# RWKV branch of a hybrid trunk layer: next heads' preparation and last heads' norm placed inside each scan

**Profile.** How to read it: one execution, slowest core, us unless ns; L and a number is a source line. 1 busy time by engine, 2 the same in 40 slices (tenths; PEclk the granted TensorE clock), 3 DMA queues, 4 the chain that set the end, 5 groups by cost and what they waited for, 6 DMA issues and landing times. The chain is left out here.

```text
span 2651.8 us, 55433 instructions
## 1 busy us (share of the span) xinstructions
PE 2176.7 (82%) x24113; PEld 1756.8 (66%) x24113; DVE 1041.8 (39%) x2184; ACT 648.2 (24%) x1475; POOL 311.3 (12%) x358
## 2 busy tenths in 40 slices
PE   8878888888747769879779699689999379999950
PEld 8767777768746559759679499235455268887840
DVE  1555444234866264364454644431133200001036
ACT  2301111136544233333423423110011011111111
POOL 0000000004500111111111110311100300000011
PEclk9989888888978769779789799889999589999985
DMA  5222223213212200000000000023221089999954
GB/s 223 80 80 84 94 102 103 103 38 126 83 52 92 88 1 4 32 2 4 32 3 4 31 4 4 18 103 111 89 70 66 16 309 353 355 361 355 353 192 175
DMA packets 80573, 291.45 MB, mean 110 GB/s; under 512 B 7608, under 2 KB 36208, under 8 KB 68848
## 3 DMA queue, kind: packets, MB, share of 16 engines
q1 hardware_dynamic: 47184, 211.32, 21.9%
q0 software_dynamic: 11504, 42.00, 4.5%
q10 hardware_dynamic: 21680, 35.13, 3.9%
HBM read 237.05 MB, written 51.36 MB: 109 GB/s over the span
## 5 line engine op out<-in xcount | busy, mean ns | idle before, releaser
L2373 PEld LDWEIGHTS f_pab<-f_xt,f_w 128*128 128x128 f32 x2240 | 257.9, 193 | 17.4 <-issue 17.4
L2373 PE MATMUL f_pab<-f_xt,f_w 128*128 128x128 f32 x2240 | 258.2, 276 | 0.8 <-ACT f_xt L2403 0.8
L306 PE MATMUL b_ps<-b_h_hi,b_w_lo 128*128 128x512 f32 (+1 forms) x672 | 248.4, 370 | 9.6 <-DVE b_h_lo L378 8.3
L306 PE MATMUL b_ps<-b_h_lo,b_w_hi 128*128 128x512 f32 (+1 forms) x672 | 246.4, 367 | 0.0
L306 PE MATMUL b_ps<-b_h_hi,b_w_hi 128*128 128x512 f32 (+1 forms) x672 | 245.6, 365 | 0.0
L306 PEld LDWEIGHTS b_ps<-b_h_hi,b_w_lo 128*128 128x128 f32 x672 | 136.3, 203 | 27.4 <-issue 10.1
L306 PEld LDWEIGHTS b_ps<-b_h_lo,b_w_hi 128*128 128x128 f32 x672 | 136.3, 203 | 17.3
L306 PEld LDWEIGHTS b_ps<-b_h_hi,b_w_hi 128*128 128x128 f32 x672 | 135.8, 202 | 18.0
L1724 DVE TENSOR_TENSOR q_zz<-d_two_i,q_pn 128x128 f32<-128x128 f32 x400 | 99.9, 283 | 108.7 <-PE q_pn L1592 108.3
L1965 PE MATMUL e_pp<-y,e_wp 128*128 128x512 f32 (+1 forms) x384 | 137.7, 521 | 0.0
L2388 PE MATMUL f_po<-f_w,f_act 128*128 128x512 f32 x280 | 129.0, 603 | 3.8 <-issue 1.0
(11 more groups left out here) (365 smaller groups left out, 4371.2 us busy)
## 6 DMA issues: line engine op xcount, KB each, us to landing
f_w<-in_w SPq DMA_DIRECT2D x35, 2048.0 KB, 9.4
f_w<-in_w SPq DMA_DIRECT2D x35, 1024.0 KB, 9.8
ys_scratch<-f_out ACTq DMA_DIRECT2D x35, 512.0 KB, 8.8
b_wmod<-in_w_mod ACTq DMA_DIRECT2D x16, 1024.0 KB, 6.0
w_first<-in_w_in SPq DMA_DIRECT2D x14, 1024.0 KB, 4.7
sig_scratch<-b_stage POOLq DMA_DIRECT2D x20, 640.0 KB, 3.2
c_bc<-row_scratch SPq DMA_DIRECT2D x20, 512.0 KB, 3.8
a_wmod<-in_w_mod SPq DMA_DIRECT2D x4, 2048.0 KB, 14.7
```

The source lines that it names most:

```text
L306: mm = pe.matmul(ps[j % 2][:, n, 0:width], rounded(wt[:, j // 2, k, (j % 2) * P:(j % 2 + 1) * P]), rounded(ht[:, k, first:first + width]), ...
L2373: mm = pe.matmul(pab[:, b, w, f * P:(f + 1) * P], w13[:, b, w, k, f * P:(f + 1) * P], xt[:, b, k], start=(k == 0), stop=(k == KD - 1))
```

**Old kernel.**

| what | us |
|---|---|
| median of 3 runs (2652.66 to 2655.66) | 2654.4 |
| the profiled execution | 2653.55 |
| its span | 2651.8 |
| TensorE busy | 2176.7 (82%) |
| VectorE busy | 1041.8 (39%) |
| ScalarE busy | 648.2 (24%) |
| GpSimd busy | 311.3 (12%) |
| RWKV part, from the projection's first work to the norm's end | 742.4 to 1743.0 |

**Computes.**

```python
xr, xw, xk, xv, xi, xg = (xa + xx * p['rwkv_mu'][j] for j in range(6))
r = (xr @ p['rwkv_w_r']); k = (xk @ p['rwkv_w_k']); v = (xv @ p['rwkv_w_v'])
g = (jax.nn.sigmoid(xg @ p['rwkv_g1']) @ p['rwkv_g2'])
kk = (k * p['rwkv_k_k']); kk = kk / max(sqrt(sum(kk * kk)), 1e-12)          # per head
for d in range(2):                                                          # forward, backward
    w = -softplus(-(w0[d] + tanh(xw @ w1[d]) @ w2[d])) - 0.5
    decay = exp(-exp(w))
    a = sigmoid(a0[d] + (xi @ a1[d]) @ a2[d])
    kd = k * (1.0 + (a - 1.0) * k_a)
    y, S = rwkv7_scan(r, decay, kd, v, -kk, kk * a, S0[:, d], reverse=(d == 1))
    y_sum = y_sum + y
    bonus = bonus + sum(r * kd * r_k) * v                                   # per head
yn = head_norm(y_sum) * ln_g + ln_b
y = (yn + bonus) * g
```

**Change tried.** In `phase_b`, `partial` gets two halves: TensorE sums part n from half n mod 2, and `make_part(n)` waits for the sums of part n−2.

`phase_d_project` takes the jobs in the order w, i, r, k, v, g and does more. After w, and again after i, come eight rank products (four pairs, two directions), each with a sigmoid and a 640 KB store. After each chunk of k its squares are summed by 20 small matmuls; the inverse norms are spread by `spread` items and stored beside r and k. v is made with tokens on the partitions (`tokens`). After g come four gate products. The constants are made here too. There are four weight slots rather than two.

The preparation becomes a class `Operands`, in ten units of 256 tokens and one direction; the norm becomes a class `Norm` for one pair, on outputs with tokens on the partitions. `phase_d_first` prepares pair 0 alone. The scan of pair p then holds in its hand-written order the units of pair p+1 (`builds`) and the norm of pair p−1 (`norms`), and `phase_d_last` is the norm of pair 3. Operands have two buffers. The scan no longer transposes v (it loads v with tokens on the partitions, `vt`), `right_side` no longer waits for the transposes, and the outputs come with tokens on the partitions (`yt`). `phase_d_prepare`, `phase_d_constants` and `phase_head_norm("ya")` go.

```diff
-        partial = ctx.enter_context(nc.sbuf_tensor("b_partial", [P, 2, 256], F32))
+        partial = ctx.enter_context(nc.sbuf_tensor("b_partial", [P, 2, 2, 256], F32))
...
-                wait_reuse(dve, mod_summed, n)
+                half = n % 2
+                if n >= 2:
+                    dve.wait_ge(mod_summed, n - 1)
...
-    jobs = [("r", 0, 0, 4), ("w", 1, 12, 1), ("k", 2, 4, 4), ("i", 4, 13, 1), ("v", 3, 8, 4), ("g", 5, 14, 1)]
-    RING = 8
+    jobs = [("w", 1, 1), ("i", 4, 1), ("r", 0, 4), ("k", 2, 4), ("v", 3, 4), ("g", 5, 1)]
+    COLUMNS = [12, 13, 0, 1, 2, 3, 4, 5, 6, 7, 10, 11, 8, 9, 14]
+    RING, WSLOTS = 8, 4
+    work = [("proj", "w", 0, 0)]
+    work += [("rank", 0, p, d) for p in range(4) for d in range(2)]
+    work += [("proj", "i", 1, 1)]
+    work += [("rank", 1, p, d) for p in range(4) for d in range(2)]
+    work += [("proj", "r", 2, 2 + f) for f in range(4)]
+    work += [("proj", "k", 3, 6 + f) for f in range(4)]
+    work += [("tokens", "v", 4, g) for g in range(3)]
+    work += [("spread", 0), ("tokens", "v", 4, 3), ("spread", 1), ("tokens", "v", 4, 4), ("spread", 2), ("spread", 3)]
+    work += [("proj", "g", 5, 14)]
+    work += [("gate", p) for p in range(4)]
...
+                elif kind == "rank":
+                    _, which, p, d = item
+                    pe.wait_ge(loaded, 64)
+                    pe.wait_ge(read, chunk_item[which] + 1)
+                    rows = slice(64 * d, 64 * d + 64)
+                    for m, (first, width) in enumerate(BLOCKS):
+                        mm = pe.matmul(bank[:, m, 0:width], w2[rows, which, p * P:(p + 1) * P], hid[rows, which, first:first + width], start=True, stop=True)
...
+    def exps(self, act, k):
...
+        act.activation(self.eneg[:, k % 2], self.cum[:, k % 2], ACT.Exp, scale=-DECAY_C).then_inc(self.eneg_set, 1)
+        act.activation(self.epos[:, k % 2], self.cum[:, k % 2], ACT.Exp, scale=DECAY_C).then_inc(self.epos_set, 1)
...
+    def r_side(self, engine, k):
+        self.wait_rkn(engine, k // 2)
+        engine.wait_ge(self.eneg_set, k + 1)
+        engine.tensor_tensor(self.out(self.ar, k, 1), self.chunked(self.rkn[:, k // 2 % 2, 0]), self.chunked(self.eneg[:, k % 2]), ALU.mult).then_inc(self.r_set, 1)
...
+            for k in range(UNITS + 1):
+                if k < UNITS:
+                    u.sums(dve, k)
+                if k >= 1:
+                    u.ends(dve, k - 1)
+                    u.r_side(dve, k - 1)
+                    u.a_side(dve, k - 1)
+                    u.k_side(dve, k - 1)
...
+            for k in range(UNITS):
+                u.shift(pool, k)
+                u.keys(pool, k)
+                if k % 2 == 1:
+                    u.key_sum(pool, k // 2)
+                u.b_side(pool, k)
...
+            m.means(dve)
+            m.center(dve)
+            m.variances(dve)
+            m.invert(dve)
+            m.scale(dve)
+            m.apply_gain(dve)
+            m.add_extra(dve)
+            for g in range(3):
+                m.finish(dve, g, banks[g])
...
-                    for x in range(3):
+                    for x in range(2):
...
-                pe.wait_ge(t_set, i + 1)
...
+                if builds and j >= 2 and j % 2 == 0:
+                    if norms and j == 10:
+                        pe.wait_ge(m.done, 1)
+                    o.bonus_sums(pe, j // 2 - 1, px)
+                if norms and j >= 9:
+                    turn_norm(j - 9)
...
                     product_masks(a)
                     correction(a, 2)
                     correction(b, 2)
+                    if builds:
+                        o.sums(dve, j)
...
                 if back:
                     carry(a - 2)
+                    if builds:
+                        o.ends(dve, j - 1)
+                        o.r_side(dve, j - 1)
                 if now:
                     product_masks(b)
                     correction(a, 4)
                     correction(b, 4)
+                if builds and j >= 2 and j % 2 == 0:
+                    o.bonus_source(dve, j // 2 - 1)
+                if norms and j == 0:
+                    m.means(dve)
...
                 if back:
                     right(b - 2)
                 if now:
+                    if builds:
+                        o.exps(act, j)
                     advanced(a, 4)
                     advanced(b, 4)
...
+            for j in range(ROUNDS + 1):
+                ahead = j + 1 < ROUNDS
+                if builds and j >= 1:
+                    o.a_side(pool, j - 1)
+                    o.b_side(pool, j - 1)
+                    o.k_side(pool, j - 1)
+                if builds and j < UNITS:
+                    o.keys(pool, j)
+                    if j % 2 == 1:
+                        o.key_sum(pool, j // 2)
+                    o.shift(pool, j)
+                if ahead:
+                    plus_identity(2 * j + 2)
+                    plus_identity(2 * j + 3)
+                if norms:
+                    for at, step in ((1, m.center), (5, m.scale), (6, m.apply_gain), (7, m.extra), (8, m.add_extra)):
+                        if j == at:
+                            step(pool)
...
+        phase_d_first(c)
+        for p in range(HEADS_P):
+            phase_d_scan(c, p)
+        phase_d_last(c)
```

More of the change, by code:

```diff
@@ new lines, in _ @@
+            count, next_w = [0] * 2, 2
+            for n, item in enumerate(work):
+                while next_w < 15 and (next_w < WSLOTS or (chunk_item[next_w - WSLOTS] if next_w < 14 else v_last) <= n):
+                    load_w(next_w)
+                    next_w += 1
+                if n == at[("proj", "r", 2, 2)]:
+                    sp.wait_ge(ready, n)
+                    sp.dma_start(w2[:, 0], io["w_g2"]).then_inc(gate_in, 16)
+                if n not in stores:
+                    continue
+                kind, k = item[0], stores.index(n)
+                sp.wait_ge(read, n + 1)
+                slot = stage[:, k % 2]
+                if kind == "rank":
+                    _, which, p, d = item
+                    dst = c.su[p, d, :, which]
+                elif kind == "tokens":
+                    tiles = tiles_of(item[3])
+                    dst = c.v_rows[tiles[0] * P:(tiles[-1] + 1) * P, :].rearrange("(t p) n -> p t n", p=P)
+                    slot = slot[:, 0:1024].rearrange("p (t n) -> p t n", t=2)
+                elif kind == "spread":
+                    dst = c.rkn[item[1], :, 2]
+                elif kind == "gate":
+                    dst = c.gate_s[item[1]]
+                else:
+                    dst = c.rkn[(item[3] - 2) % 4, :, "rk".index(item[1])]
+                sp.dma_start(dst, slot).then_inc(stored[k % 2], 16)
+                count[k % 2] += 16
@@ new lines, in _, with phase_d_last @@
+            for b in range(PIECES):
+                u.bonus_sums(pe, b, px)
+def phase_d_last(c):
+    nc, io = c.nc, c.io
+    with ExitStack() as ctx:
+        sem = semaphores(nc, ctx, "l3_")
+        m = Norm(c, ctx, sem, 3, "l3_")
+        banks = [ctx.enter_context(nc.psum_tensor(f"l3_px{i}", [P, 512], F32)) for i in range(3)]
+        stored = sem("stored")
+        block = ctx.enter_context(nc.Block())
+        @block.sync
+        def _(sp):
+            m.load(sp)
+            sp.dma_start(io["new_s"], c.s_out[:, :, :, :]).then_inc(stored, 16)
+            sp.wait_ge(stored, 16)
+            sp.wait_ge(m.gate_in, 16)
+        @block.vector
+        def _(dve):
+            m.means(dve)
[7 more added lines that the diff above has]
+                m.finish(dve, g, banks[g])
@@ L1475, in _ @@
+            m.square(act)
+            m.root(act)
         @block.gpsimd
         def _(pool):
[L1477 to L1482 removed]
+            m.extra(pool)
@@ L1485, in phase_d_scan, with _ @@
+        @block.tensor
+        def _(pe):
+            for g in range(3):
+                m.turn(pe, g, banks[g])
 def phase_d_scan(c, p):
     nc = c.nc
+    ar, kb, pend, vt, yt = c.ar[p % 2], c.kb[p % 2], c.pend[p % 2], c.vt[p % 2], c.yt[p % 2]
+    builds, norms = p + 1 < HEADS_P, p >= 1
     np_, ns = PROMPT // RC, SAMPLE // RC
@@ L1814, in _ @@
                 if now:
+                    if norms and j == 2:
+                        m.square(act)
+                    if norms and j == 4:
+                        m.root(act)
                     advanced(a, 5)
```

1021 lines of the change are left out of this document (537 added, 484 removed).

**Effect.** Faster: a run takes 7.2% less time than it did.

The changed kernel takes 2463.93 us (median of 4 runs, 2463.76 to 2464.02) against 2655.03: a ratio of 0.928, with a 95% interval of 0.9265 to 0.9297. That is 191 us less where 134 were forecast. The profiled execution took 2463.85 us, with a span of 2462.3.

The account below looks back on a forecast made before the run. Preparations and head norm were taken as chains through engines, the in-projection as TensorE waiting for partials. Terms −83 −155.3 −58 +13 +90 +56 +4 = −133.3 took 2653.55 to 2520 us, range 2450 to 2595.

Parts of the forecast that it names:

- parts 1 to 3: In-projection stalls removed (−83 us), preparations of pairs 1 to 3 gone as stages (−155.3), head norm mostly hidden (−58).
- rival A: More gained: rank products at full clock (−22), scans almost free (+10 instead of +56); 2452 us, chance 0.20.
- In-projection, −83: Two halves of the modulation partials end TensorE's eight 7.3 us waits and slow restarts; bounds 0 to 90 us gained.
- First stage, 66: Preparing pair 0 alone: GpSimd 4.5 plus VectorE 1.9 us per unit, ten units, adding up; +13, bounds 57 to 75.
- Projection, +90: Projection and constants grow from 170.1 to 260 us, mainly from sixteen rank products (66.5); bounds +64 to +108.
- The floor of 2.75 an item: In the projection, a rank product takes at least 2.75 us: eviction 2.2 plus store 3.3, over two alternating buffers.
- Scans, +60: Four scans +56 us from building operands and norming inside them, bounds +10 to +110; scan-to-scan borders +4.
- The fewer records I count as nothing: In the scans, fewer TensorE records from no longer transposing v were given no gain.
- 14 more: Norm of the previous pair inside a scan: 14 us more in scans 1 and 2, 7 in scan 3.
- The 0.65 for a building round: Scan rounds that build the next pair's operands cost 0.65 us more each, 7 a scan for three scans.
- Rivals B and D: B (0.20): GpSimd and VectorE exclude each other mostly, scans +110, 2592; D (0.06): VectorE waits each time, scans +223, 2696.
- Rival C: In-projection stall stays: second half late behind the single weight buffer's load, some 13 of 83 gained; 2590 us, chance 0.06.

**Why the prediction was right, and where it was mis-sized.**

The direction, the range and the mechanism of parts 1 to 3 held; what was thought to limit the scans and the first stage did not. The time was 56 us below the predicted 2520, at the side of rival A, whose 2452 is nearer. Rival A's cause was half right: the scans with their borders were cheaper (+30, between its +14 and the forecast's +60), and the rank products cost 49.2 (24.0 and 25.2 for the two rows of eight), where rival A had 44.

- *In-projection, −83.* Right within 3: the last store, no longer hidden, took back 5.1.
- *Head norm, −58.* Right within 4.
- *First stage, 66.* "So the two add up rather than overlap" was the step that failed. Of VectorE's 1.9 us in a unit most lies beside GpSimd, whose operations are stretched by some 0.17 when they meet; 5.07 us a unit where 6.4 were added up, and the stage came out at 56.5, just under its lower bound of 57. That the exclusion exists was right. The product of 4.06 us in the earlier trace rows did not end with GpSimd's, as the prediction read it, but 1.35 us behind it (952.59 against 951.24), about the 1.49 that it takes alone: VectorE waited, and then did its work.
- *Projection, +90.* The term mis-sized is the rank products: 66.5 taken, 49.2 measured, since the clock was 0.64 to 0.74 there and not 0.50. The other terms, 193.5 in sum, came to 195.1. The 1.36 of the earlier trace rows was read as 768 columns; the three evictions of that line are 256, 512 and 512 wide, so it was 1.36 for 1280, and a rank product's eviction with its sigmoid took 1.63, not 2.2. The floor of 2.75 an item rested on it, and with it the lower bound of 64 and rival A's 44.
- *Scans, +60.* Two terms failed. "The fewer records I count as nothing" should have been −18 for the transposes of v: rounds without building fell from 12.32 to 11.86 us, ten rounds in four scans, and the doubled transposes show that this is TensorE's price for records. The 480 small records that came back, 14 us at that price, are in the two figures that follow. The forecast saw a clock of 0.97 and 95% busy and still argued by chains. And the norm's "14 more" was 8: the nine rounds up to the last of scan 3 cost it 1.6 (107.2 us, where those of the second scan before less the v records make 105.6), the tail of transposes and finishing 6.0 (26.4 against 20.4 from the last round's start). The 0.65 for a building round held for the gaps: from the second round on a round of the first scan lasts 12.77 on the mean, where one without building lasts 11.86, and 0.23 of these 0.91 are the bonus sums, which the forecast had counted with the records. Of the waits that it named, the one on the exponentials came, 5.7 us in all; the other was on the correction behind the second product masks, 4.3. So the forecast of 60 missed in these two terms, the records and the norm.
- *Rivals B and D.* They needed GpSimd to hold up the scan. With 71 us more of GpSimd the scans lengthened by 3.2, no more than equal scans differ and far from B's growth of 110. *Rival C* is out: no wait on the partials or their load.

**What to carry to other kernels.**

Where an engine issues without gaps, as TensorE does in these scans, price a change there by its instructions on that engine, in both signs; work given to the other engines costs only where it stands ahead of something that engine awaits, some tenths of a microsecond in a round. A gap that is closed at one such place can come back in part at the next, so move both before judging one. Before a stage's difference of some microseconds is believed, see how much the same stage differs between profiles of kernels that leave it alone. Where VectorE and GpSimd share a stage and both read SBUF, try the stage on VectorE alone.

**What was not expected of the hardware.**

- TensorE idles 0.2 to 2.2 us in a scan with nothing to wait for that the profile shows, and each time a packet of the instruction queue has landed 1.2 to 1.6 us before it goes on. The longest of these stalls stand 4 to 8 us behind the issue of a load in 256-byte pieces that nothing in the scan is waiting for yet; with pieces of 5 KB 0.7 was the most.
- VectorE and GpSimd slow each other by different amounts: a product of 256 columns 0.41 to 0.94 on VectorE, 0.72 to 0.97 on GpSimd.
- Rank products of 64 rows kept TensorE 88% busy for 24 and 25 us at 0.74 and 0.64 of its clock; the 64×64 records of the scans had 0.94 to 0.97.
